# Taking a filter's norm into gate and bias terms on GpSimd, and copying spectral results out on ScalarE

## The chip, the cores and the metric

The kernel runs on one core of a Trainium2 chip. The time is device microseconds from the start to the end of one execution; the figure given is the median of several runs. Engines: PE is TensorE (matmul), PEld its weight load, DVE is VectorE, ACT is ScalarE, POOL is GpSimd, SP is SyncE, which here only issues DMAs. TensorE's clock is granted at one of two levels, 1.2 and 2.4 GHz; the profile shows it as 0.5 and 1.0.

## The reference

One encoder layer on 2048 and 256 tokens: a Hyena mixer of order 2 beside an attention mixer, then a mixture of experts. The part that matters is the long convolution of the Hyena mixer, whose filter is divided by its norm, the sum of its absolute values:

```python
k = k / jnp.sum(jnp.abs(k), axis=0, keepdims=True)
return jnp.fft.rfft(k, axis=0)

def fft_conv(z, kf, bias):
    zf = jnp.fft.rfft(zf32, n=2 * L, axis=1)
    y = jnp.fft.irfft(zf * kf, n=2 * L, axis=1)[:, :L]
    return y + zf32 * bias.astype(jnp.float32)

z = x1.astype(jnp.float32) * fft_conv(v, kf[:, 0], bias[0])
z = x2.astype(jnp.float32) * fft_conv(z, kf[:, 1], bias[1])
```

The norm is one number per channel, so it may be divided out anywhere behind the spectral product.

## The kernel before

After attention the kernel runs, for each of the two orders, a "first stage" and a "spectral stage", and then the merge. The tile `z` (128 x 18 x 1536, f32) stays in SBUF: for each of 18 token tiles it holds `v` (columns 0 to 511) and the two gates `x1`, `x2`. Each stage is a block of its own: all engines meet at its end, so no engine goes on before the slowest.

`first_stage` works over 18 tiles: it makes the filter taps (TensorE `pH`, VectorE L1851), sums and differences of them (GpSimd L1716, L1717), sums their absolute values for the norm (VectorE L1870, into `s["norm"]`), and transforms taps and `z` (TensorE `pA`, `pZ`). In the second order it also closes the first convolution: the last transform goes into `pY`, GpSimd multiplies `z` by the bias (`bias_z`, L1705), VectorE adds (L1858) and multiplies by the gate (L1860). At the end it takes the reciprocal of the norm, 128x512 at a time (L1891).

`spectrum_products` has 38 steps. In step n SP loads rows of both spectra and a table; ScalarE makes the high f16 half of the rows (`prepare`, L2022), VectorE the low half (L2096); TensorE makes the products `pK` (L2057) and `pX` (L2067) of halves and table; ScalarE copies `pX` out (`move_x`, L2029), VectorE multiplies it with `pK` (`multiply`, L2105), TensorE transforms back into `pG` (`backward`, L2077, two steps behind), and VectorE copies that out, times the inverse norm (`move`, L2115); SP stores it, seven steps behind. Rows are prepared two steps ahead. Each engine follows the order in which its function is written: VectorE `multiply(n)`, `prepare(n+2)`, `move(n-2)`; ScalarE `move_x(n)`, `prepare(n+2)`; TensorE `forward(n)`, `backward(n-2)`. `forward(n)` waits for the low halves of step n and for the product of step n-2. The inverse norm is made ahead of the loop (L2130). GpSimd has one small operation in this stage. At step 19 SP loads what the next stage needs, the bias among it.

`merge` closes the second convolution the same way, with `bias_z` on GpSimd (L2282), add and gate on VectorE (L2532, L2534), then normalises (`norm_y`, two scalings, L2542), turns the tile (TensorE L2459) and multiplies by the output weights (TensorE L2496); GpSimd also makes the low half of its result (L2307).

Of the kernel before, what the change touches and what calls it, by code (L numbers as in the profile page):

```python
# [9 lines left out]
ALU = mybir.AluOpType  # L10
# [1588 lines left out]
def first_stage(nc, io, s, order):  # L1599
# [8 lines left out]
    with ExitStack() as ctx:  # L1608
# [7 lines left out]

        w3, decay, negt, bias = (s["ahead"][name] for name in ("w3", "decay", "negt", "bias"))
        fold = sb("fold", [P, 2, 5, P])
# [10 lines left out]
        if closes:  # L1629
            gin, zb, biased_y = sb("gin", [P, GB, 2, DH]), sb("zb", [P, DH]), sb("biased_y", [P, DH])  # L1630
            pY = ps("pY")
            g_in = [sem(f"g_in{n}") for n in range(GB)]
            y_made, biased, closed = sem("y_made"), sem("biased"), sem("closed")
        rest_in, fold_in, zeroed, windows = sem("rest_in"), sem("fold_in"), sem("zeroed"), sem("windows")
# [65 lines left out]
        @block.gpsimd  # L1700
        def _(pool):
            def bias_z(i):
                if i:
                    pool.wait_ge(closed, 2 * (i - 1) + 1)
                pool.tensor_tensor(zb[:, :], s["z"][:, i, 0:DH], bias[:, :], ALU.mult).then_inc(biased, 1)  # L1705

            if closes:
                bias_z(0)
            for i in range(NT):
                if closes and i + 1 < NT:  # L1710
                    bias_z(i + 1)
                pool.wait_ge(tapped, i + 1)
                if i >= RING:
                    pool.wait_ge(a_made, 2 * (i - RING) + 2)
                plus, minus, r = tap[:, i % TAPS, 0, :], tap[:, i % TAPS, 1, :], i % RING
                pool.tensor_tensor(sd[:, r, 0, :], plus, minus, ALU.add).then_inc(mixed, 1)  # L1716
                pool.tensor_tensor(sd[:, r, 1, :], plus, minus, ALU.subtract).then_inc(mixed, 1)  # L1717
# [117 lines left out]
        def _(dve):  # L1835
# [8 lines left out]
            def step(i):  # L1844
# [8 lines left out]
                if closes:  # L1853
                    dve.wait_ge(y_made, i + 1)
                    dve.wait_ge(biased, i + 1)
                    if i:
                        dve.wait_ge(closed, 2 * i)
                    dve.tensor_tensor(biased_y[:, :], pY[:, i % 2, :], zb[:, :], ALU.add).then_inc(closed, 1)  # L1858
                    dve.wait_ge(closed, 2 * i + 1)
                    dve.tensor_tensor(s["z"][:, i, 0:DH], biased_y[:, :], s["z"][:, i, DH:2 * DH], ALU.mult).then_inc(closed, 1)  # L1860
# [48 lines left out]
def spectrum_products(nc, io, s, order):  # L1909
# [12 lines left out]
    with ExitStack() as ctx:  # L1922
# [28 lines left out]
        t_in = [sem(f"t_in{r}") for r in range(TABS)]  # L1951
        ahead_in = sem("ahead_in")
        cross_in, high_made, low_made = sem("cross_in"), sem("high_made"), sem("low_made")
        x_made, x_moved, k_made, multiplied = sem("x_made"), sem("x_moved"), sem("k_made"), sem("multiplied")
        g_made, g_moved, unscaled = sem("g_made"), sem("g_moved"), sem("unscaled")
        g_out = [sem(f"g_out{r}") for r in range(OUTS)]
        src, dst = ([stage_rows(io[x], g) for g in range(2)] for x in ("F", "G"))
# [13 lines left out]
        def _(sp):  # L1971
# [28 lines left out]
            for r in range(OUTS):  # L2000
                sp.wait_ge(g_out[r], 16 * (sum(NB) // OUTS))
            sp.wait_ge(ahead_in, coming)

        @block.gpsimd
        def _(pool):
            pool.memset(mhalf[:, :], -0.5).then_inc(consts, 1)
            pool.wait_ge(consts, 1)
            pool.wait_ge(floored, 1)
            pool.tensor_tensor(scale[:, 0:1], sized_by[:, 0:1], mhalf[:, :], ALU.pow).then_inc(rooted, 1)

        @block.scalar
        def _(act):
# [12 lines left out]
            def move_x(n):  # L2025
# [3 lines left out]
                act.activation(xs[:, n % 2, :], pX[n % 2][:, :], ACT.Copy, scale=TAB_SCALE ** -2).then_inc(x_moved, 1)  # L2029

            act.wait_ge(summed, 1)
            act.activation(each[:, 0:NT], pSum[:, 0:NT], ACT.Copy, accum_out=total[:, 0:1]).then_inc(totalled, 1)
# [3 lines left out]
            for n in range(STEPS):  # L2036
                move_x(n)
                if n + PREP < STEPS:
                    prepare(n + PREP)

        @block.tensor
# [49 lines left out]
        def _(dve):  # L2091
# [15 lines left out]

            def move(n):
                if n < 0 or opens(n):
                    return  # L2110
                c = results[n]
                dve.wait_ge(g_made, n + 1)
                if c >= OUTS:
                    dve.wait_ge(g_out[c % OUTS], 16 * (c // OUTS))
                dve.tensor_tensor(gg[:, c % OUTS, :], pG[c % 2][:, :], inverse[:, place(n)[0], :], ALU.mult).then_inc(g_moved, 1)  # L2115

            dve.wait_ge(totalled, 2)
# [8 lines left out]
            for n in range(PREP):  # L2126
                prepare(n)

            dve.wait_ge(backed, 2)
            dve.tensor_scalar(inverse[:, :, :], s["norm"][:, :, 0, :], back[:, 0:1], back[:, 1:2], ALU.mult, ALU.mult  # L2130
                              ).then_inc(unscaled, 1)
            dve.wait_ge(unscaled, 1)
            for n in range(STEPS):
                multiply(n)
                if n + PREP < STEPS:
                    prepare(n + PREP)
                move(n - LAG)
            for n in range(STEPS - LAG, STEPS):
                move(n)


def merge(nc, io, s):
# [8 lines left out]
    with ExitStack() as ctx:  # L2151
# [15 lines left out]
        ogain, w_sum = s["ahead"]["negt"][:, 0:KD], s["ahead"]["negt"][:, KD:2 * KD]  # L2167
        bias, zb = s["ahead"]["bias"], s["ahead"]["decay"]
        scaled_gain = sb("scaled_gain", [P, KD])
# [31 lines left out]
        x_in = [sem(f"x_in{b}") for b in range(2)]  # L2201
        inverted, chain, biased = sem("inverted"), sem("chain"), sem("biased")
        squared, eps_y, root_y, y_normed = sem("squared"), sem("eps_y"), sem("root_y"), sem("y_normed")
# [67 lines left out]
        def _(pool):  # L2271
# [6 lines left out]

            def bias_z(t):
                if t >= 2:  # L2280
                    pool.wait_ge(chain, 2 * t - 3)
                pool.tensor_tensor(zb[:, t % 2, :], z[:, t, 0:DH], bias[:, :], ALU.mult).then_inc(biased, 1)  # L2282

            def of_y(t):
# [34 lines left out]
            pool.tensor_tensor(w_scale[:, :], w_size[:, :], mhalf[:, 0:1], ALU.pow).then_inc(w_scaled, 1)  # L2319
            bias_z(0)  # L2320
            of_y(0)
            bias_z(1)
            for t in range(NT):
                if t + 1 < NT:
                    of_y(t + 1)
                if t + 2 < NT:
                    bias_z(t + 2)
                if t:
                    low_x(t - 1)
                if t == 0:  # L2330
                    scale_x()
                of_x(t)
# [189 lines left out]
        def _(dve):  # L2522
            def close(t):
# [4 lines left out]
                if t >= 2:  # L2528
                    dve.wait_ge(squared, 2 * t - 2)
                    dve.wait_ge(y_normed, 2 * t - 2)  # L2530
                dve.wait_ge(biased, t + 1)
                dve.tensor_tensor(out, pV[:, :], zb[:, b, :], ALU.add).then_inc(chain, 1)  # L2532
                dve.wait_ge(chain, 2 * t + 1)
# [1060 lines left out]
```

## Time and profile before

| | us |
|---|---|
| median of 3 runs | 2775.66 (2771.51 to 2777.75) |
| the profiled execution | 2790.35 |
| span of its instructions | 2788.6 |
| TensorE busy in the span | 2489.5 (89%) |
| VectorE busy | 1913.8 (69%) |
| ScalarE busy | 1644.2 (59%) |
| GpSimd busy | 1195.0 (43%) |

The stages that the change touches lie between 1388 and 2062 us of the span: the first spectral stage to 1524, the second first stage to 1636, the second spectral stage to 1773, then the merge. A busy share says little there, since several engines are busy most of the time; the views by stretch and the timeline show who waits for whom. TensorE's records are pipelined and overlap, so the time of a step is read from start to start.

### The profile page before, as it was taken

The page shows a single profiled execution, that of the slowest core. Times are in us where ns is not written, and L with a number is a line of the kernel's source. Part 1 is how long each engine was busy: PE and PEld are TensorE (multiplying, and loading weights), DVE is VectorE, ACT ScalarE, POOL GpSimd, SP SyncE. Part 2 cuts the span into 40 slices and gives each one's busy share as a digit, 9 for nine tenths or more (in the row PEclk, how much of TensorE's full clock was granted, in tenths as well). Part 3 has the DMA queues.
Part 4 walks back from the last instruction along what each step waited for, and adds up shares of the span by engine and source line. Part 5 has one row for each costly group of instructions (what it writes and reads, how often), then busy time and mean ns, then how long its engine had stood idle before and what let it go on. Part 6 is the DMA issues. An engine that isn't in the chain of part 4 may idle for free. (4 is left out here: it accounts for less than half of the span.)

```text
span 2788.6 us, 50881 instructions
## 1 busy us (share of the span) xinstructions
PE 2489.5 (89%) x20011; PEld 1381.9 (50%) x20011; DVE 1913.8 (69%) x2602; ACT 1644.2 (59%) x2323; POOL 1195.0 (43%) x1032
## 2 busy tenths in 40 slices
PE   6899999779999999998899989799953799999997
PEld 4455555435555555554333223255432566666664
DVE  5546666447777777776898989666636477777773
ACT  6634444337777777777754755434333567666651
POOL 1234444326666666666600920134411444445531
PEclk9999999859999999998999999899975899999999
DMA  7413334334321111113697779665552999999972
GB/s 188 130 37 132 119 131 154 110 77 145 107 47 40 39 32 40 39 40 114 253 311 266 263 268 318 217 160 164 163 165 84 252 259 265 259 268 273 268 192 55
DMA packets 396905, 449.16 MB, mean 161 GB/s; under 512 B 210142, under 2 KB 275038, under 8 KB 394400
## 3 DMA queue, kind: packets, MB, share of 16 engines
q1 hardware_dynamic: 372624, 373.91, 44.2%
q0 software_dynamic: 12288, 38.05, 5.9%
q10 hardware_dynamic: 11792, 34.41, 3.5%
q8 instruction: 138, 2.26, 0.3%
q14 instruction: 63, 0.52, 0.1%
HBM read 270.60 MB, written 137.91 MB: 146 GB/s over the span
## 5 line engine op out<-in xcount | busy, mean ns | idle before, releaser
L1243 POOL TENSOR_TENSOR at_p<-at_pf,at_p 128x512 f16<-128x512 f32 x325 | 422.0, 1307 | 270.0 <-ACT at_p L1378 269.3
L1500 DVE TENSOR_REDUCE at_mxs<-at_pM 128x1 f32<-128x512 f32 x512 | 327.3, 685 | 158.4 <-PE at_pM L1410 157.1
L1377 ACT ACTIVATE at_pf<-at_pS,at_scale 128x1024 f32<-128x1024 f32 x260 | 289.5, 1114 | 158.6 <-PE at_pS L1438 157.4
L1378 ACT ACTIVATE at_p<-at_pS,at_scale 128x1024 f16<-128x1024 f32 x260 | 287.7, 1106 | 0.0
L1461 PE MATMUL at_pO<-at_vv,at_p 128*128 128x65 f16 x2080 | 222.0, 194 | 2.6 <-POOL at_p L1243 2.5
L1462 PE MATMUL at_pO<-at_vv,at_p 128*128 128x64 f16 x2080 | 221.6, 196 | 0.0
L1464 PE MATMUL at_pO<-at_vv,at_p 128*128 128x65 f16 x2080 | 221.0, 193 | 0.0
L3330 PE MATMUL ex_pG<-ex_x_both,mo_hi 128*128 128x288 f16 x1024 | 192.8, 288 | 26.3 <-DMA ex_x_both<-ex_ys 26.3
L1410 PE MATMUL at_pM<-at_kT,at_qT 96*128 96x512 f16 x512 | 167.7, 396 | 50.7 <-DVE at_mxs L1500 37.9
L1461 PEld LDWEIGHTS at_pO<-at_vv,at_p 128*128 128x128 f16 x2080 | 195.2, 97 | 34.9 <-issue 3.0
L1462 PEld LDWEIGHTS at_pO<-at_vv,at_p 128*128 128x128 f16 x2080 | 195.4, 98 | 31.1 <-issue 1.4
L1436 PE MATMUL at_pS<-at_qT,at_kT 97*128 97x512 f16 (+1 forms) x528 | 202.2, 383 | 3.5 <-DMA at_qT<-at_nmx 2.2
L1437 PE MATMUL at_pS<-at_qT,at_kT 96*128 96x512 f16 (+1 forms) x528 | 201.9, 382 | 0.0
L1438 PE MATMUL at_pS<-at_qT,at_kT 96*128 96x512 f16 (+1 forms) x528 | 200.7, 380 | 0.0
L1464 PEld LDWEIGHTS at_pO<-at_vv,at_p 128*128 128x128 f16 x2080 | 195.1, 100 | 0.0
L3330 PE MATMUL ex_pU<-ex_x_both,mo_hi 128*128 128x288 f16 x1024 | 193.1, 288 | 0.0
L1243 DVE TENSOR_TENSOR at_p<-at_pf,at_p 128x512 f16<-128x512 f32 x195 | 166.8, 856 | 29.8 <-ACT at_p L1378 29.8
L2496 PE MATMUL mg_pU<-z,mg_yT 128*128 128x512 f16 x576 | 172.6, 382 | 6.4 <-DVE mg_yL L2573 5.8
L817 PE MATMUL pj_ps<-pj_xT,pj_wH 128*128 128x512 f16 (+1 forms) x480 | 171.7, 358 | 0.7 <-issue 0.7
L817 PE MATMUL pj_ps<-pj_xL,pj_wH 128*128 128x512 f16 (+1 forms) x480 | 171.7, 358 | 0.0
L817 PE MATMUL pj_ps<-pj_xT,pj_wL 128*128 128x512 f16 (+1 forms) x480 | 171.7, 358 | 0.0
L3330 PE MATMUL ex_pU<-ex_x_both,mo_lo 128*128 128x288 f16 x512 | 147.5, 288 | 0.0
(414 smaller groups left out, 6212.0 us busy)
## 6 DMA issues: line engine op xcount, KB each, us to landing
sp_rows<-s_F SPq DMA_DIRECT2D x76, 512.0 KB, 5.4
s_F<-fs_a SPq DMA_DIRECT2D x72, 512.0 KB, 3.2
mo_raw<-in_w_gate SPq DMA_DIRECT2D x32, 1024.0 KB
mo_raw<-in_w_up SPq DMA_DIRECT2D x32, 1024.0 KB
mo_down<-in_w_down SPq DMA_DIRECT2D x32, 1024.0 KB, 4.9
s_QK<-pj_R ACTq DMA_DIRECT2D x18, 1024.0 KB, 3.9
s_G<-sp_gg SPq DMA_DIRECT2D x72, 256.0 KB, 4.1
sp_tab<-tab_spec SPq DMA_DIRECT2D x76, 224.0 KB, 4.0
```

What stands on the lines that cost most here:

```text
L817: last = pe.matmul(pU[n % 2][:, 0:width], w[ch % 2][:, k, :], x[:, k, t0:t0 + width], start=(k == 0 and w is wH and x is xT), stop=(k == K ...
L1243: eng.tensor_tensor(p2[r][:, half, :], pf[:, r, half, :], p1[r][:, half, :], ALU.subtract).then_inc(own_done if own(g, half) else others_d ...
L1377: act.activation(pf[:, r, :, :], pS[g % 2][:, :, :], ACT.Exp, scale=scale[:, 0:1])
L1378: act.activation(p1[r][:, :, :], pS[g % 2][:, :, :], ACT.Exp, scale=scale[:, 0:1]).then_inc(p_made, 1)
L1436: pe.matmul(out, k1[b][0:QH + 1, keys], q1[b][0:QH + 1, queries], start=True, stop=False)
L1437: pe.matmul(out, k1[b][0:QH, keys], q2[b][0:QH, queries], start=False, stop=False)
L1438: last = pe.matmul(out, k2[b][0:QH, keys], q1[b][0:QH, queries], start=False, stop=True)
L1461: pe.matmul(out, p1[r][:, half, tile], vv[b][:, of_v, 0:VC1], start=first, stop=False, skip_group_check=True)
L1462: pe.matmul(out[:, 1:], p1[r][:, half, tile], vv[b][:, of_v, VC1:], start=False, stop=False, skip_group_check=True)
L1464: last = pe.matmul(out, p2[r][:, half, tile], vv[b][:, of_v, 0:VC1], start=False, stop=close, skip_group_check=True)
L1500: dve.tensor_reduce(mxs[:, j // NC, j % NC:j % NC + 1], pM[j % 2][:, :], AX.X, ALU.max).then_inc(pM_free, 1)
L3330: last = pe.matmul(out[f % 2][:, 0:NTOK], w[b][:, g, k, f * P:(f + 1) * P], x[b][:, k, :], start=(k == 0 and w is hi and x is xT), stop=(k ...
```

## The change

In each spectral stage GpSimd multiplies the gate of this order by the inverse norm, in place, for all 18 tiles; then it multiplies the reciprocal of the inverse norm by the bias (two operations), and `z` by that, in place, for all 18 tiles. VectorE makes that reciprocal (128x1024) behind step 1 of its loop, where the inverse norm is now made too. The result of a spectral step is copied out by ScalarE without a factor, behind `prepare(n+2)` in its queue, instead of by VectorE. With that, `bias_z` goes from the first stage and from the merge, where VectorE adds `z` itself. GpSimd waits in the spectral stage for the bias to be loaded (`ahead_in`).

```diff
@@ first_stage, gpsimd
-            def bias_z(i):
-                if i:
-                    pool.wait_ge(closed, 2 * (i - 1) + 1)
-                pool.tensor_tensor(zb[:, :], s["z"][:, i, 0:DH], bias[:, :], ALU.mult).then_inc(biased, 1)
...
@@ first_stage, vector
-                    dve.tensor_tensor(biased_y[:, :], pY[:, i % 2, :], zb[:, :], ALU.add).then_inc(closed, 1)
+                    dve.tensor_tensor(biased_y[:, :], pY[:, i % 2, :], s["z"][:, i, 0:DH], ALU.add).then_inc(closed, 1)
@@ spectrum_products
+        AHEAD = 16 * (7, 3)[order]
+        of_bias = s["norm"][:, :, 1, :]
@@ spectrum_products, gpsimd
+            pool.wait_ge(unscaled, 2)
+            for i in range(NT):
+                gate = s["z"][:, i, (1 + order) * DH:(2 + order) * DH]
+                pool.tensor_tensor(gate, gate, inverse[:, group_of(i), :], ALU.mult).then_inc(gated, 1)
+            pool.wait_ge(ahead_in, AHEAD)
+            for g in range(2):
+                pool.tensor_tensor(of_bias[:, g, :], of_bias[:, g, :], s["ahead"]["bias"][:, :], ALU.mult).then_inc(weighted, 1)
+            for i in range(NT):
+                now = s["z"][:, i, 0:DH]
+                pool.wait_ge(weighted, group_of(i) + 1)
+                pool.tensor_tensor(now, now, of_bias[:, group_of(i), :], ALU.mult).then_inc(biased, 1)
+            pool.wait_ge(gated, NT)
+            pool.wait_ge(biased, NT)
@@ spectrum_products, scalar
+            def move(n):
+                if n < 0 or opens(n):
+                    return
+                c = results[n]
+                act.wait_ge(g_made, n + 1)
+                if c >= OUTS:
+                    act.wait_ge(g_out[c % OUTS], 16 * (c // OUTS))
+                act.activation(gg[:, c % OUTS, :], pG[c % 2][:, :], ACT.Copy).then_inc(g_moved, 1)
...
+                move(n - LAG)
@@ spectrum_products, vector
-                dve.tensor_tensor(gg[:, c % OUTS, :], pG[c % 2][:, :], inverse[:, place(n)[0], :], ALU.mult).then_inc(g_moved, 1)
...
             for n in range(STEPS):
                 multiply(n)
                 if n + PREP < STEPS:
                     prepare(n + PREP)
-                move(n - LAG)
+                if n == 1:
+                    dve.wait_ge(backed, 2)
+                    dve.tensor_scalar(inverse[:, :, :], s["norm"][:, :, 0, :], back[:, 0:1], back[:, 1:2], ALU.mult, ALU.mult
+                                      ).then_inc(unscaled, 1)
+                    dve.wait_ge(unscaled, 1)
+                    dve.reciprocal(of_bias, inverse[:, :, :]).then_inc(unscaled, 1)
@@ merge, gpsimd
-                pool.tensor_tensor(zb[:, t % 2, :], z[:, t, 0:DH], bias[:, :], ALU.mult).then_inc(biased, 1)
@@ merge, vector
-                dve.tensor_tensor(out, pV[:, :], zb[:, b, :], ALU.add).then_inc(chain, 1)
+                dve.tensor_tensor(out, pV[:, :], z[:, t, 0:DH], ALU.add).then_inc(chain, 1)
```

## Rows read from the trace of the kernel before

**Rows 1.** Windows of 50 us: busy of PE, PEld, DVE, ACT, POOL; clock, DMA share, GB/s.

```profile
1400.00:1450.00 50.00, 50.00 (x290) 19.20 (x291) 48.68 (x62) 27.82 (x47) 0.00 (x0) 1.00 0.88 291
...
1550.00:1600.00 50.00, 48.70 (x150) 14.47 (x148) 46.40 (x49) 40.83 (x66) 48.84 (x29) 0.97 0.86 297
```

**Rows 2.** Timeline, first spectral stage: start, length, engine, line, operation, [idle before].

```profile
1400.77 1.40 DVE L2096 SCALAR_TENSOR_TENSOR sp_low<-sp_rows,sp_scale,sp_high 128x512 f16<-128x512 f32 x2
...
1402.09 1.22 DVE L2105 TENSOR_TENSOR sp_pk<-sp_pK,sp_xs 128x1024 f32<-128x1024 f32 x1
...
1402.40 0.41 PE L2057 MATMUL sp_pK<-sp_high,sp_tab 64*64 64x512 f16 x4
...
1403.23 1.40 DVE L2096 SCALAR_TENSOR_TENSOR sp_low<-sp_rows,sp_scale,sp_high 128x512 f16<-128x512 f32 x2
...
1405.64 0.41 PE L2057 MATMUL sp_pK<-sp_high,sp_tab 64*64 64x512 f16 x4
...
1407.18 0.69 DVE L2115 TENSOR_TENSOR sp_gg<-sp_pG,sp_inverse 128x512 f32<-128x512 f32 x1
...
1408.88 0.41 PE L2057 MATMUL sp_pK<-sp_high,sp_tab 64*64 64x512 f16 x4
```

**Rows 3.** Five lines of the kernel: count, ns min/median/max, first and last start.

```profile
L2115 DVE TENSOR_TENSOR sp_gg<-sp_pG,sp_inverse x72: 681/684/692, 1407.2 to 1769.1; 128x512 f32<-128x512 f32 x72
...
L2029 ACT ACTIVATE sp_xs<-sp_pX x76: 575/597/599, 1396.4 to 1764.0; 128x512 f32<-128x512 f32 x76
...
L2096 DVE SCALAR_TENSOR_TENSOR sp_low<-sp_rows,sp_scale,sp_high x152: 740/744/752, 1392.1 to 1760.0; 128x512 f16<-128x512 f32 x152
...
L1891 DVE RECIPROCAL hy_norm<-fs_pH x4: 3294/3321/3348, 1380.2 to 1632.5; 128x512 f32<-128x512 f32 x4
...
L2130 DVE TENSOR_SCALAR sp_inverse<-hy_norm,sp_back x2: 805/806/807, 1396.2 to 1645.6; 128x1024 f32<-128x1024 f32 x2
```

**Rows 4.** Windows of 1 us around the start of the first spectral stage.

```profile
1381.00:1382.00 1.00, 0.72 (x2) 0.00 (x0) 1.00 (x1) 0.00 (x0) 0.00 (x0) 1.00 0.54 205
...
1385.00:1386.00 1.00, 0.00 (x0) 0.00 (x0) 1.00 (x1) 0.00 (x0) 0.00 (x0) 0.83 0.00 0
...
1393.00:1394.00 1.00, 0.97 (x12) 0.43 (x12) 0.55 (x1) 0.00 (x0) 0.00 (x0) 0.50 1.05 403
...
1395.00:1396.00 1.00, 1.00 (x4) 0.31 (x3) 1.00 (x2) 0.49 (x1) 0.00 (x0) 0.55 1.07 425
```

**Rows 5.** Timeline of the second first stage, GpSimd, then VectorE.

```profile
1544.40 1.27 POOL L1717 TENSOR_TENSOR fs_sd<-fs_tap 128x512 f32<-128x512 f32 x1
1545.63 1.73 POOL L1705 TENSOR_TENSOR fs_zb<-z,ahead_bias 128x512 f32<-128x512 f32 x1
...
1549.56 1.26 POOL L1717 TENSOR_TENSOR fs_sd<-fs_tap 128x512 f32<-128x512 f32 x1
...
1545.06 1.16 DVE L1860 TENSOR_TENSOR z<-fs_biased_y,z 128x512 f32<-128x512 f32 x1
...
1549.51 0.68 DVE L1858 TENSOR_TENSOR fs_biased_y<-fs_pY,fs_zb 128x512 f32<-128x512 f32 x1
```

**Rows 6.** Timeline: two operations of the attention stage, three of the merge.

```profile
1045.41 0.69 DVE L1243 TENSOR_TENSOR at_p<-at_pf,at_p 128x512 f16<-128x512 f32 x1 [0.43 <-ACT at_p L1378]
...
1045.45 1.66 POOL L1243 TENSOR_TENSOR at_p<-at_pf,at_p 128x512 f16<-128x512 f32 x1 [1.31 <-ACT at_p L1378]
...
1858.66 3.75 DVE L2542 TENSOR_SCALAR mg_yn<-mg_y,mg_ry 128x512 f32<-128x512 f32 x2 [0.87 <-POOL mg_ry L2291]
...
1858.60 1.26 POOL L2282 TENSOR_TENSOR ahead_decay<-z,ahead_bias 128x512 f32<-128x512 f32 x1
1859.82 2.31 POOL L2307 TENSOR_TENSOR hy_norm<-mg_xn,hy_norm 128x1024 f16<-128x1024 f32 x1
```

**Rows 7.** Timeline of TensorE: late in the second first stage, early in the merge.

```profile
1621.81 1.13 PE L1796 MATMUL fs_pZ<-z,hy_first 64*128 64x512 f32 x4 [1.26 <-DVE fs_a L1878]
...
1786.47 1.94 PE L2459 MATMUL mg_pY<-mg_eye,mg_yn 128*128 128x128 f32 x8 [6.70 <-DVE mg_yn L2542]
```

More of the change, by code:

```diff
@@ L1615, in first_stage @@
         sem = semaphores(nc, ctx, f"fs{order}_")
-        w3, decay, negt, bias = (s["ahead"][name] for name in ("w3", "decay", "negt", "bias"))
+        w3, decay, negt = (s["ahead"][name] for name in ("w3", "decay", "negt"))
         fold = sb("fold", [P, 2, 5, P])
@@ L1629, in first_stage @@
         if closes:
-            gin, zb, biased_y = sb("gin", [P, GB, 2, DH]), sb("zb", [P, DH]), sb("biased_y", [P, DH])
+            gin, biased_y = sb("gin", [P, GB, 2, DH]), sb("biased_y", [P, DH])
             pY = ps("pY")
             g_in = [sem(f"g_in{n}") for n in range(GB)]
-            y_made, biased, closed = sem("y_made"), sem("biased"), sem("closed")
+            y_made, closed = sem("y_made"), sem("closed")
         rest_in, fold_in, zeroed, windows = sem("rest_in"), sem("fold_in"), sem("zeroed"), sem("windows")
@@ L1701, in _ @@
         def _(pool):
-            def bias_z(i):
-                if i:
-                    pool.wait_ge(closed, 2 * (i - 1) + 1)
-                pool.tensor_tensor(zb[:, :], s["z"][:, i, 0:DH], bias[:, :], ALU.mult).then_inc(biased, 1)
-            if closes:
-                bias_z(0)
             for i in range(NT):
-                if closes and i + 1 < NT:
-                    bias_z(i + 1)
                 pool.wait_ge(tapped, i + 1)
@@ L1854, in step @@
                     dve.wait_ge(y_made, i + 1)
-                    dve.wait_ge(biased, i + 1)
                     if i:
                         dve.wait_ge(closed, 2 * i)
-                    dve.tensor_tensor(biased_y[:, :], pY[:, i % 2, :], zb[:, :], ALU.add).then_inc(closed, 1)
+                    dve.tensor_tensor(biased_y[:, :], pY[:, i % 2, :], s["z"][:, i, 0:DH], ALU.add).then_inc(closed, 1)
                     dve.wait_ge(closed, 2 * i + 1)
@@ L1955, in spectrum_products @@
         g_made, g_moved, unscaled = sem("g_made"), sem("g_moved"), sem("unscaled")
+        weighted, biased, gated = sem("weighted"), sem("biased"), sem("gated")
+        of_bias = s["norm"][:, :, 1, :]
         g_out = [sem(f"g_out{r}") for r in range(OUTS)]
@@ L2001, in _ @@
                 sp.wait_ge(g_out[r], 16 * (sum(NB) // OUTS))
-            sp.wait_ge(ahead_in, coming)
+            assert coming == AHEAD
+            sp.wait_ge(ahead_in, AHEAD)
         @block.gpsimd
@@ L2039, in _ @@
                     prepare(n + PREP)
+                move(n - LAG)
+            for n in range(STEPS - LAG, STEPS):
+                move(n)
         @block.tensor
@@ L2106, in multiply @@
                                   ).then_inc(multiplied, 1)
[L2108 to L2114, printed above, removed]
-                dve.tensor_tensor(gg[:, c % OUTS, :], pG[c % 2][:, :], inverse[:, place(n)[0], :], ALU.mult).then_inc(g_moved, 1)
             dve.wait_ge(totalled, 2)
@@ L2127, in _ @@
                 prepare(n)
[L2129 to L2132, printed above, removed]
             for n in range(STEPS):
@@ L2136, in _ @@
                     prepare(n + PREP)
-                move(n - LAG)
-            for n in range(STEPS - LAG, STEPS):
-                move(n)
+                if n == 1:
[4 more added lines that the diff above has]
+                    dve.reciprocal(of_bias, inverse[:, :, :]).then_inc(unscaled, 1)
 def merge(nc, io, s):
@@ L2167, in merge @@
         ogain, w_sum = s["ahead"]["negt"][:, 0:KD], s["ahead"]["negt"][:, KD:2 * KD]
-        bias, zb = s["ahead"]["bias"], s["ahead"]["decay"]
         scaled_gain = sb("scaled_gain", [P, KD])
@@ L2201, in merge @@
         x_in = [sem(f"x_in{b}") for b in range(2)]
-        inverted, chain, biased = sem("inverted"), sem("chain"), sem("biased")
+        inverted, chain = sem("inverted"), sem("chain")
         squared, eps_y, root_y, y_normed = sem("squared"), sem("eps_y"), sem("root_y"), sem("y_normed")
@@ L2277, in _ @@
             pool.wait_ge(consts, 4)
-            def bias_z(t):
-                if t >= 2:
-                    pool.wait_ge(chain, 2 * t - 3)
-                pool.tensor_tensor(zb[:, t % 2, :], z[:, t, 0:DH], bias[:, :], ALU.mult).then_inc(biased, 1)
             def of_y(t):
@@ L2319, in _ @@
             pool.tensor_tensor(w_scale[:, :], w_size[:, :], mhalf[:, 0:1], ALU.pow).then_inc(w_scaled, 1)
-            bias_z(0)
             of_y(0)
-            bias_z(1)
             for t in range(NT):
@@ L2325, in _ @@
                     of_y(t + 1)
-                if t + 2 < NT:
-                    bias_z(t + 2)
                 if t:
@@ L2530, in close @@
                     dve.wait_ge(y_normed, 2 * t - 2)
-                dve.wait_ge(biased, t + 1)
-                dve.tensor_tensor(out, pV[:, :], zb[:, b, :], ALU.add).then_inc(chain, 1)
+                dve.tensor_tensor(out, pV[:, :], z[:, t, 0:DH], ALU.add).then_inc(chain, 1)
                 dve.wait_ge(chain, 2 * t + 1)
```

## The prediction

> **What bounds the kernel now.** I first read the windows of 50 us over the stretch that the diff touches [rows 1]. In the first spectral stage TensorE is busy for 50.00 of 50 us at full clock; VectorE is close behind (48.68), ScalarE is at 27.82 and GpSimd does nothing at all. In the second first stage TensorE has 48.70, GpSimd 48.84 and VectorE 46.40. So in both stages an engine that the change relieves sits within 4% of TensorE, and the reader has to find out which of them sets the pace.
>
> The timeline of the first steps tells it [rows 2]. A step begins with the first L2057 product: 1402.40, 1405.64, 1408.88, so 3.24 us. The step that starts at 1402.40 and ends at 1405.64 contains no `sp_gg` copy, since VectorE makes its first one at 1407.18. It takes 3.24 us like the next one, which has it. Without that copy VectorE needs, from one start to the next, 1.14 us for the product (1402.09 to 1403.23) and 1.40 us for the two low halves, together some 2.55 us a step. TensorE sets 3.24 us; VectorE merely happens to fit. The low half for which the product of 1405.64 waits was ready at 1403.23 + 0.74 = 1403.97 (a low half takes 744 ns, [rows 3]): VectorE was 1.7 us early.
>
> **The change part by part.**
>
> *The copy of the result goes from VectorE to ScalarE.* 36 copies a stage, 684 ns on VectorE; ScalarE's nearest row, its copy of another PSUM tile of that size, is 597 ns [rows 3]. VectorE falls to 2.55 us a step. ScalarE comes to about 1.8 + 0.6 = 2.4 us (27.82 us over the 15.4 steps of the window, plus 0.6). Both stay under 3.24 us, so the copies saved are worth nothing and those added cost nothing. ScalarE's copy stands behind the next high halves in its queue and waits for a product that TensorE makes before the one for which ScalarE waits next, so no wait is queued behind another. If this cover were gone, it would be 0.6 us a step.
>
> *The inverse and a new reciprocal stand in VectorE's queue after step 1.* The inverse (0.81 us [rows 3]) stood ahead of the loop before. The reciprocal covers 128x1024 elements; the trace has it for 128x512 at 3.32 us [rows 3], so two of these less a little fixed cost: 6.5 us. VectorE reaches them when the two low halves that start at 1400.77 are done [rows 2], at 1402.17, and is free at about 1409.5. Then come the product of step 2 (1.14 us) and the first low half of step 4 (0.74 us): 1411.4. TensorE wants that half at 1405.64, so it stands for about 5.8 us: 7.4 us of delay less the 1.7 us that VectorE was early. Nothing else covers this; TensorE has products for steps 2 and 3 only. And since TensorE sets the pace afterwards, the loss is never made up. The four rows of it read PSUM and the new one reads SBUF; were it half as long for that, the loss would be about 2.6 us, on the way to rival D.
>
> An idle stretch of this length also costs clock. At the end of the first stage TensorE stops at 1381.7 and its granted clock falls from 1.00 to 0.50 (2.4 to 1.2 GHz) within the row of 1385 [rows 4]; it starts anew in the row of 1393 and has the full clock back late in the row of 1395. That is 2.9 us at half speed, a loss of 1.45 us. With 5.8 us of idleness I expect the same here: 5.8 + 1.45, and 0.2 for the second low half behind a GpSimd step: 7.4 us a stage, with 5.8 as the lower end.
>
> *38 GpSimd products a stage in place: 18 on the gate, 2 on the bias, 18 on z.* Undisturbed, one costs 1.27 us (the product that starts at 1544.40 in [rows 5]). They start when the reciprocal ends; the second lot waits for the bias, which SP loads at its step 19 of 38. A stage is 38 x 3.24 = 123 us, and 20 products of even 1.8 us are 36 us, so GpSimd ends long before the stage does and its length is not on the path. What it does to VectorE is. In the second first stage both engines add or multiply two SBUF tiles [rows 5]: VectorE's `z` product starts at 1545.06, while GpSimd's L1717 runs until 1545.67, and takes 1.16 us; GpSimd's L1705 starts at 1545.63 while VectorE is still at it, and takes 1.73 us instead of 1.27. They don't share, they take turns. The low halves of the spectral stage read two SBUF tiles too (`sp_rows` and `sp_high`), so they will take turns with the new products; the product from PSUM will not.
>
> What happens when both want to go on: in the merge two VectorE scalings follow one another, a GpSimd product runs, and another one is queued behind it [rows 6]. The pair takes 3.75 us: the first waits for the running product, then GpSimd's next (1859.82) goes ahead of the second. So they alternate. For one step of the spectral stage that gives, with what [rows 5] show of such turns: a low half, 0.74 us; GpSimd's product, which was waiting, until 1.14 us later (as from the end of `z` at 1546.22 to that of L1705 at 1547.36); the second low half, some 0.6 us after that (0.55 from the end of L1717 to that of `z`, a little more for the longer low half); then the product from PSUM beside the second GpSimd product, and 1.06 us until VectorE's next low half starts (1.14 us less the 0.08 us by which a start overlaps the end before it). The sum is 3.5 us against 3.24: 0.27 us lost a step, two GpSimd products a step. The 18 gates cover 9 steps, all of which count as VectorE comes out of the reciprocal late: 9 x 0.27 less some 0.6 us that VectorE gains while TensorE restarts at half speed, 1.8 us. The 20 products of the second lot cover 10 steps, 2.7 us, and I allow 0.5 us until the two fall into step; VectorE goes into it with the 1.7 us of [rows 2] in hand, so 1.5 us is left. Together 3.3 us a stage, between 0 (VectorE's two low halves go together) and 5.
>
> *The second first stage loses its 18 `zb` products, the merge its 18.* In the first stage GpSimd and VectorE fall behind TensorE only at the end, where TensorE waits 1.26 us for VectorE's `fs_a` [rows 7], held up by two turns of GpSimd: 1.0 us gained, at most 2. In the merge TensorE's first transposes wait for the first scaled tile (6.70 us of waiting, [rows 7]), and a `zb` product runs against that pair of scalings: 1.0 us gained, 0 to 1.3. In later tiles it is hidden: TensorE works through without that wait.
>
> **Sum.** Two stages x (7.4 + 3.3) = 21.4 us, less 1.0 and 1.0: +19.4 us. The profiled execution (2790.35 us, span 2788.6 us) is 0.5% above the median of the runs shown; I add the sum to the median, 2775.66 + 19.4 = 2795 us.
>
> **The rivals.**
>
> *B, three GpSimd products a step.* The price of 3.5 us rests on VectorE's low half starting just before GpSimd's next product. In the first stage VectorE's operation after the 1.14 us starts at 1549.51 and GpSimd's at 1549.56 [rows 5]; in the attention stage VectorE starts at 1045.41, GpSimd at 1045.45, VectorE is done in 0.69 us and GpSimd only after 1.66 us [rows 6]. So 40 ns ahead is enough, but 40 ns is all. If GpSimd is first, three of its products fit into a step: 1.27 + 1.73 + 1.73, less some overlap, 4.65 us, so 1.4 us lost on 6 and 6.7 steps. That is 17.8 us, less the same 0.6 and 1.7 us in hand 15.5 us, 12.2 us a stage more than I take: 2795 + 24 = 2819 us. The Trainium skill (SBUF — State Buffer, section Who interferes with whom) says that the order of issue decides who blocks, for a whole instruction; by that the whole of B hangs on those 40 ns, and the two rows just named agree with it.
>
> *C, faster: copying from PSUM was the limit.* VectorE, at 97%, would set the 3.24 us, and TensorE would only fill its waits, since the ends of its records are modelled. Then the 68 steps that have a copy and are not at a stage's ends fall to VectorE's new 2.55 us: 68 x 0.69 = 47 us gained against 21.4 lost, 2775.66 - 47 + 21.4 - 2 = 2748 us. It outweighs the loss from 0.3 us a step on. Against it: the step without the copy takes 3.24 us too. The Trainium skill (TensorEngine Tiling (Array Packing), section PSUM Bottleneck) advises sharing the copies out of PSUM between ScalarE and VectorE; here, with TensorE at 50.00 of 50 us, the rows speak against a gain from it.
>
> *D, no change: the stall is short.* If the reciprocal took 0.8 us like the inverse, TensorE would not wait, and turns cost 0 to 2 us: 2775 us. Against it: 3.32 us for half of it in four cases.
>
> **How the numbers follow.** Forecast 0.82, B 0.08, C 0.05, D 0.05. The forecast's own bounds are 2 x 5.8 less 3.3 and less 0.4 of tail, +8, to 2 x (7.9 + 5) with no gain, +26; with 3 us for the spread of the runs below it and some for B above, 2782 to 2809 us holds 8 in 10; B, C and D lie outside. Within 0.2% (5.5 us, about what a measurement of this kernel can tell from no change) fall D and what lies between it and the forecast, a reciprocal of half the length. Faster 0.05, same 0.07, slower 0.88.
>
> **What would show it.** Right: in each spectral stage one wait of TensorE of 5 to 6 us for `sp_low`, about 12 us in, with a clock of 0.5 behind it; `sp_low` at 1.2 us or more for half the stage, GpSimd's products at 1.7 us; steps of 3.5 us while they run and 3.24 us else; the copies on ScalarE at 0.6 us. Wrong: steps under 3.2 us (C), steps of 4.6 us (B), a reciprocal under 3 us (D), or TensorE waiting for ScalarE's `sp_xs`.

## The result, and the profile after

The changed kernel takes 2817.21 us (median of 4 runs, 2812.97 to 2823.43); the kernel before, run beside it, takes 2776.70 us. The ratio is 1.0139, 95% interval 1.0096 to 1.0182: slower, as forecast, but by 40 us instead of 19. The predicted range ended at 2809 us. The time is close to that of rival B, 2819 us.

Single executions of this kernel differ by 10 us and more in stages that the change does not touch: what lies ahead of the first spectral stage took 1378 to 1393 us in the nine that were profiled. So the stages are compared by themselves below: from the first `pK` product of a spectral stage to the first matmul of the stage behind it, and so on, read from the starts of TensorE's records in the timeline of one execution.

| us, in the profiled execution | 1st spectral stage | 2nd first stage | 2nd spectral stage | merge, to its first `mg_pU` |
|---|---|---|---|---|
| before | 131.71 | 117.45 | 132.11 | 17.87 |
| after | 151.99 | 118.93 | 150.96 | 16.68 |
| difference | +20.28 | +1.48 | +18.85 | -1.19 |

The sum is +39.4 us: the loss of the medians to within about 1 us, and nearly all of it in the two spectral stages. The windows of 50 us of the kernel after (columns as in [rows 1]; the third window covers 39 us) show where in the stage it lies:

```profile
1400.00:1450.00 50.00, 38.71 (x220) 14.53 (x221) 47.21 (x39) 26.44 (x47) 27.53 (x18) 0.97 0.69 215
1450.00:1500.00 50.00, 43.32 (x256) 16.34 (x249) 45.31 (x40) 30.41 (x53) 30.74 (x20) 1.00 0.88 289
1500.00:1539.00 39.00, 35.54 (x192) 13.74 (x188) 23.62 (x28) 21.59 (x37) 0.00 (x0) 1.00 0.63 220
```

TensorE had 50.00 of 50 us in [rows 1]; now it has 38.71 and 43.32 while GpSimd is at work (27.53 for the 18 gate products, 30.74 for the 20 of the second lot), and 35.54 of 39 at the end of the stage, when GpSimd has stopped, as in the kernel before (35.44 of the same last stretch). VectorE looks as busy as before, at 47.21, though it has lost its copies: 4.3 us of that are the rest of the reciprocal (until 1404.32), and another part of what is recorded as busy is now waiting within an instruction.

**The stall.** VectorE's timeline of the kernel after (start, length, engine, line), and TensorE's first product behind it:

```profile
1396.93 0.81 DVE L2145 TENSOR_SCALAR sp_inverse<-hy_norm,sp_back 128x1024 f32<-128x1024 f32 x1
1397.77 6.55 DVE L2148 RECIPROCAL hy_norm<-sp_inverse 128x1024 f32<-128x1024 f32 x1
1404.24 1.16 DVE L2124 TENSOR_TENSOR sp_pk<-sp_pK,sp_xs 128x1024 f32<-128x1024 f32 x1
...
1406.32 0.64 PE L2076 MATMUL sp_pK<-sp_high,sp_tab 64*64 64x512 f16 x4 [5.77 <-DVE sp_low L2115]
```

And the windows of 1 us around it, columns as in [rows 4]:

```profile
1405.00:1406.00 1.00, 0.00 (x0) 0.00 (x0) 1.00 (x2) 0.00 (x0) 1.00 (x2) 0.99 0.00 0
1406.00:1407.00 1.00, 0.68 (x8) 0.43 (x12) 1.00 (x2) 0.00 (x0) 1.00 (x1) 0.50 0.00 0
...
1409.00:1410.00 1.00, 1.00 (x3) 0.59 (x3) 1.00 (x2) 0.55 (x2) 1.00 (x2) 0.80 0.82 127
```

This part went as worked out: a reciprocal of 6.55 us (forecast 6.5), a wait of TensorE of 5.77 us (5.8), and then a granted clock of 0.50, back to full within the row of 1409.

**The turns.** The same view, two moments later in that stage. In the first, GpSimd goes ahead; in the second, from 1468.01 on, VectorE does:

```profile
1410.71 1.75 DVE L2115 SCALAR_TENSOR_TENSOR sp_low<-sp_rows,sp_scale,sp_high 128x512 f16<-128x512 f32 x1
...
1411.88 1.72 POOL L2007 TENSOR_TENSOR z<-z,sp_inverse 128x512 f32<-128x512 f32 x1
1412.39 1.21 DVE L2124 TENSOR_TENSOR sp_pk<-sp_pK,sp_xs 128x1024 f32<-128x1024 f32 x1
...
1413.52 1.85 DVE L2115 SCALAR_TENSOR_TENSOR sp_low<-sp_rows,sp_scale,sp_high 128x512 f16<-128x512 f32 x1
1413.56 1.27 POOL L2007 TENSOR_TENSOR z<-z,sp_inverse 128x512 f32<-128x512 f32 x1
...
1414.79 1.72 POOL L2007 TENSOR_TENSOR z<-z,sp_inverse 128x512 f32<-128x512 f32 x1
1415.30 1.75 DVE L2115 SCALAR_TENSOR_TENSOR sp_low<-sp_rows,sp_scale,sp_high 128x512 f16<-128x512 f32 x1
...
1416.98 1.21 DVE L2124 TENSOR_TENSOR sp_pk<-sp_pK,sp_xs 128x1024 f32<-128x1024 f32 x1
...
1417.11 0.39 PE L2086 MATMUL sp_pX<-sp_high,sp_tab 128*128 128x512 f16 x1 [0.79 <-DVE sp_low L2115]
...
1468.01 1.21 DVE L2124 TENSOR_TENSOR sp_pk<-sp_pK,sp_xs 128x1024 f32<-128x1024 f32 x1
...
1469.15 0.74 DVE L2115 SCALAR_TENSOR_TENSOR sp_low<-sp_rows,sp_scale,sp_high 128x512 f16<-128x512 f32 x1
1469.19 1.83 POOL L2014 TENSOR_TENSOR z<-z,hy_norm 128x512 f32<-128x512 f32 x1
...
1469.81 1.75 DVE L2115 SCALAR_TENSOR_TENSOR sp_low<-sp_rows,sp_scale,sp_high 128x512 f16<-128x512 f32 x1
...
1471.48 1.21 DVE L2124 TENSOR_TENSOR sp_pk<-sp_pK,sp_xs 128x1024 f32<-128x1024 f32 x1
```

At 1413.52 VectorE's low half is recorded 40 ns ahead of GpSimd's product; yet the product takes its undisturbed 1.27 us, and the low half 1.85 instead of 0.74. The second low half then waits for the next product. From one product from PSUM to the next it is 1416.98 - 1412.39 = 4.59 us, with three GpSimd products in it. At 1469.15 the two starts lie 40 ns apart as well, and there VectorE goes ahead (0.74 against 1.83): two products, 1471.48 - 1468.01 = 3.47 us. Call it a meeting when a low half and a GpSimd product come up together like this behind the product from PSUM. There are 24 in the two stages. VectorE's recorded start leads by 32 to 47 ns in all of them; GpSimd goes first in 19, VectorE in 5.

What the starts don't show, the ends of the operations ahead do. VectorE's product from PSUM ends at 1412.39 + 1.21 = 1413.60, GpSimd's product at 1411.88 + 1.72 = 1413.60. Both became free to run at the same moment, when the low half before them ended (1410.71 + 1.75 = 1412.46), and both need 1.14 us from there. So it is a tie, to within 7 ns in all 24 meetings.

### The profile page after: what moved, and what is told of

Same layout as the page of the kernel before. It is cut to its first block and busy times, and to the rows that moved or that the text cites. A ratio compares the mean times of both kernels' runs of the same rounds, so it can differ in the third digit from the quotient of the medians.

```text
span 2816.4 us, 50908 instructions
## 1 busy us (share of the span) xinstructions
PE 2486.3 (88%) x20011; PEld 1379.7 (49%) x20011; DVE 1915.3 (68%) x2532; ACT 1681.8 (60%) x2395; POOL 1249.1 (44%) x1072
## 5 line engine op out<-in xcount | busy, mean ns | idle before, releaser
L2115 DVE SCALAR_TENSOR_TENSOR sp_low<-sp_rows,sp_scale,sp_high 128x512 f16<-128x512 f32 x152 | 156.4, 1068 | 10.0 <-ACT sp_high L2029 10.0
```

## The experiments

All edits are to the changed kernel, unless the kernel before is named. Each table row gives the stages as above, and the median and its ratio to the kernel before run beside it, where it was timed more than once; a single execution is given for completeness and not compared.

| run | 1st spectral | 2nd first | 2nd spectral | merge start | median, us | ratio (95%) |
|---|---|---|---|---|---|---|
| e1, no long reciprocal | 144.79 | 117.59 | 144.88 | 16.43 | 2806.94 | 1.0089 (1.0060 to 1.0119) |
| e2, products paced | 138.56 | 118.23 | 139.31 | 16.32 | 2801.49 | 1.0068 (1.0048 to 1.0088) |
| e3, tiny operation ahead | 142.70 | 118.20 | 142.27 | 17.02 | 2806.90 | 1.0105 (1.0064 to 1.0147) |
| e4, products of 480 columns | 151.12 | 118.64 | 150.93 | 16.45 | 2835.22, one run | |
| e5, e1 and e2 together | 131.13 | 118.97 | 132.32 | 15.90 | 2784.60 | 1.0017 (0.9998 to 1.0036) |
| e6, before without `zb` | 131.80 | 118.09 | 132.23 | 17.09 | 2790.41, one run | |
| e7, before with ScalarE's copy | 131.90 | 117.81 | 132.38 | 17.14 | 2794.29, one run | |

**e1: the long reciprocal goes.** The sum of absolute values stands in PSUM at the end of the first stage anyway; it is kept, and scaled.

```diff
@@ first_stage, scalar, at the end
+            act.wait_ge(topped, 2)
+            act.wait_ge(normed, 2)
+            act.activation(s["norm"][:, 1, 1, :], pH[:, 1, :], ACT.Copy).then_inc(kept, 1)
+            act.wait_ge(inverted, 1)
+            act.activation(s["norm"][:, 0, 1, :], pH[:, 0, :], ACT.Copy).then_inc(kept, 1)
...
@@ spectrum_products, vector, behind step 1
-                    dve.wait_ge(unscaled, 1)
-                    dve.reciprocal(of_bias, inverse[:, :, :]).then_inc(unscaled, 1)
+                    dve.tensor_scalar(of_bias, of_bias, scale[:, 0:1], scale[:, 1:2], ALU.mult, ALU.mult).then_inc(unscaled, 1)
```

> The changed kernel without its long reciprocal: ScalarE copies the sum of absolute values out of PSUM at the end of the first stage (two copies, beside VectorE's reciprocals there), and VectorE makes the second factor from it with one scaling of about 0.81 us. GpSimd's products stay as they are. Theory T (the loss has two parts that add up: a stall of 7.4 us a stage behind the reciprocal, and the turns with GpSimd, about 12.5 us a stage): the wait of 5.77 us and the slow clock behind it go, steps of 4.6 us stay; 2817.2 - 2 x 7.4 = 2802 us. Rival S (the two parts cover one another, since VectorE is late for GpSimd's sake anyway while the first products run): at most 2 us a stage come back, 2813 us or more.

TensorE's waits in the first spectral stage of e1 (line, what it waited for, us in total, times, longest):

```profile
PE sp_pX L2095 <- DVE sp_low L2124: 8.4, 13, 0.8
PE sp_pK L2085 <- DVE sp_low L2124: 6.1, 2, 5.0
PE sp_pK L2085 <- issue: 4.1, 9, 0.8
```

And the line of the new scaling (count, ns min/median/max):

```profile
L2156 DVE TENSOR_SCALAR hy_norm<-hy_norm,sp_scale x2: 803/806/809, 1400.3 to 1663.0; 128x1024 f32<-128x1024 f32 x2
```

The scaling takes 0.81 us. The 6.1 us are two waits at the start of the stage, and the kernel before has them too (6.3 us in two). The wait of 5.77 us is gone, and what is left is short, 0.8 us at a time: 8.4 us for `sp_low` and 4.1 us at "issue", where the profile shows nothing that is waited for; together 12.5 us, which come with the turns. The stages are 7.20 and 6.08 us shorter than in the changed kernel, and 13.1 and 12.8 us longer than before. So stall and turns add up (theory T; rival S allowed 2 us a stage at most), and the turns alone cost 13 us a stage, not 3.3. The median, 2806.94 us, lies above the 2802 expected, with 2802 inside its interval. The meetings are as close as before: GpSimd goes first in 17 of 22.

**e2: one product a step.** Each GpSimd product waits for the second low half of a further step, and so starts beside VectorE's product from PSUM.

```diff
@@ spectrum_products, gpsimd
+                pool.wait_ge(low_made, min(2 * (i + 5), 2 * STEPS))
                 pool.tensor_tensor(gate, gate, inverse[:, group_of(i), :], ALU.mult).then_inc(gated, 1)
...
+                pool.wait_ge(low_made, min(2 * (NT + g + 5), 2 * STEPS))
                 pool.tensor_tensor(of_bias[:, g, :], of_bias[:, g, :], s["ahead"]["bias"][:, :], ALU.mult).then_inc(weighted, 1)
...
+                pool.wait_ge(low_made, min(2 * (NT + 2 + i + 5), 2 * STEPS))
                 pool.tensor_tensor(now, now, of_bias[:, group_of(i), :], ALU.mult).then_inc(biased, 1)
```

> The changed kernel with its reciprocal, but each GpSimd product waits until VectorE has made the second low half of one more step, so that it runs beside the product from PSUM, one a step. Theory T: no turns; low halves 0.74 us, GpSimd's products 1.27 us, steps 3.24 us; the stall of 5.8 us stays. 2817.2 - 2 x 12.5 = 2792 us. Rival L (what VectorE loses goes with the amount of GpSimd's work, whoever goes first): the products are as many and as long, so the sum of lost time stays near 12.5 us a stage, spread over more steps: 2810 us or more.

Two lines of e2 (count, ns min/median/max):

```profile
L2118 DVE SCALAR_TENSOR_TENSOR sp_low<-sp_rows,sp_scale,sp_high x152: 737/744/915, 1382.8 to 1765.5; 128x512 f16<-128x512 f32 x152
...
L2008 POOL TENSOR_TENSOR z<-z,sp_inverse x36: 1265/1271/1277, 1403.0 to 1714.0; 128x512 f32<-128x512 f32 x36
```

Its timeline in one step:

```profile
1415.46 1.27 POOL L2008 TENSOR_TENSOR z<-z,sp_inverse 128x512 f32<-128x512 f32 x1 [1.97 <-DVE sp_low L2118]
...
1416.08 1.23 DVE L2127 TENSOR_TENSOR sp_pk<-sp_pK,sp_xs 128x1024 f32<-128x1024 f32 x1 [0.70 <-issue]
...
1417.22 0.74 DVE L2118 SCALAR_TENSOR_TENSOR sp_low<-sp_rows,sp_scale,sp_high 128x512 f16<-128x512 f32 x1
```

The same gate products, all 36 of them, now take 1.27 us each, the low halves 0.74 (four of 152 take 0.85 to 0.92), and neither waits for the other's whole instruction, although GpSimd's product runs beside VectorE's from 1416.08 to 1416.73. So it is not the amount of GpSimd's work that costs (rival L falls), but where it meets a low half. The stages are 6.85 and 7.20 us longer than before: that is the stall, forecast at 7.4. The median was expected at 2792 us and is 2801.49; the stages, the merge among them, account for +13.3 us over the kernel before, the lower end of the interval (1.0048 x 2779.02 us, or 13.3 us). What the medians show beyond that is not in the stages that were changed, and is not explained here.

**e3: GpSimd a little late.** A fill of one column stands ahead of each product; the work is the same.

```diff
+                pool.memset(pause[:, i:i + 1], 0.0)
                 pool.tensor_tensor(gate, gate, inverse[:, group_of(i), :], ALU.mult).then_inc(gated, 1)
...
```

> The changed kernel with one more, tiny GpSimd operation (a fill of one column) ahead of each of its 36 long products a stage. Theory T (VectorE's product from PSUM and GpSimd's product are released together, and whose operation ends a few ns earlier goes next): GpSimd is now always late, VectorE's first low half goes ahead, two products a step, steps of 3.5 us in place of 4.6; 19 steps x 0.25 = 4.8 us a stage instead of 12.5, so 2817.2 - 15.4 = 2802 us. Rival L (GpSimd's work alone counts): more work on GpSimd, 2817 us or a little more.

One step of its timeline:

```profile
1412.00 1.69 POOL L2009 TENSOR_TENSOR z<-z,sp_inverse 128x512 f32<-128x512 f32 x1
1412.48 1.21 DVE L2127 TENSOR_TENSOR sp_pk<-sp_pK,sp_xs 128x1024 f32<-128x1024 f32 x1
...
1413.61 0.73 DVE L2118 SCALAR_TENSOR_TENSOR sp_low<-sp_rows,sp_scale,sp_high 128x512 f16<-128x512 f32 x1
1413.63 0.10 POOL L2008 MEMSET sp_pause<- 128x1 f32 x1
1413.68 1.80 POOL L2009 TENSOR_TENSOR z<-z,sp_inverse 128x512 f32<-128x512 f32 x1
```

GpSimd's operation ahead of the long product now ends at 1413.63 + 0.10 = 1413.73, 40 ns behind VectorE's at 1413.69, and VectorE goes first: in 32 of 32 meetings, in steps of 3.47 us. More work on GpSimd makes each stage about 9 us shorter than in the changed kernel (142.70 and 142.27). Less the stall of e2, the turns cost 4.1 and 3.0 us here: that is near the 3.3 us that the prediction took. The median, 2806.90 us, could not have told the theories apart: its interval, 2797 to 2820 us, holds both 2802 and 2817.

**e4: GpSimd a little early.** The products are narrower by 32 columns.

```diff
-                pool.tensor_tensor(gate, gate, inverse[:, group_of(i), :], ALU.mult).then_inc(gated, 1)
+                pool.tensor_tensor(gate[:, 0:480], gate[:, 0:480], inverse[:, group_of(i), 0:480], ALU.mult).then_inc(gated, 1)
...
```

> The changed kernel with GpSimd's 36 long products a stage cut to 480 of 512 columns; the last 32 channels of gate and z stay without their factor. Less work, each product some 75 ns shorter. Theory T: GpSimd now ends ahead of VectorE's product in every step, so it goes first in every step and three of its products fit into each; no step of 3.5 us is left, all 12.7 steps with products take 4.4 to 4.5 us, 15 us lost a stage instead of 12.5. The spectral stages, 152.0 and 151.0 us long in the changed kernel, become 1 to 4 us longer, though the work shrinks. Rival L: a sixteenth less is lost, so each stage is about 0.8 us shorter.

One step of its timeline:

```profile
1412.43 1.65 POOL L2007 TENSOR_TENSOR z<-z,sp_inverse 128x480 f32<-128x480 f32 x1
1412.94 1.21 DVE L2124 TENSOR_TENSOR sp_pk<-sp_pK,sp_xs 128x1024 f32<-128x1024 f32 x1
...
1414.04 1.20 POOL L2007 TENSOR_TENSOR z<-z,sp_inverse 128x480 f32<-128x480 f32 x1
1414.08 1.71 DVE L2115 SCALAR_TENSOR_TENSOR sp_low<-sp_rows,sp_scale,sp_high 128x512 f16<-128x512 f32 x1
```

GpSimd's product ends at 1414.08, 70 ns ahead of VectorE's at 1414.15, and GpSimd goes first in 21 of 21 meetings, three products a step. That part came as expected. The length did not: the first stage is 0.9 us shorter than in the changed kernel and the second as long, where 1 to 4 us more were expected. A step with three products of this width takes 4.37 us (from 1414.08 to the next such start at 1418.45), just under the 4.4 to 4.5 expected, and there are 21 such steps in the two stages, where the expectation had counted 25. Who goes first in these meetings bears out theory T; by the length alone rival L (0.8 us shorter) fits no worse.

**e5: both repairs.** e1 and e2 together, with the bias loaded at step 2 instead of 19, under a semaphore of its own.

```diff
@@ spectrum_products, sync
+                if n == 2:
+                    load_bias(sp, io, s["ahead"], order, bias_in)
```

> The changed kernel with both repairs: no long reciprocal (the kept sum and one scaling, as in the first run of this study) and each GpSimd product waiting for the second low half of one more step; SP loads the bias at step 2 instead of step 19, so that the second lot of products follows the first without a pause. Theory T: the spectral stages come back to their length before (131.7 and 132.1 us from the first pK product to the next stage's first matmul), low halves 0.74 us, no wait of 5.8 us; what is left of the change is the merge's start, 1.2 us shorter. So 1 us below the kernel before, 2776 to 2778 us, within what can be told from no change. Rival P (something else in the change costs too, ScalarE's copies or the many waits of GpSimd): stages of 134 us or more, 2782 us or more.

TensorE's only waits in the first spectral stage of e5:

```profile
PE sp_pK L2090 <- DVE sp_low L2129: 6.1, 2, 5.4
```

And the line of its low halves:

```profile
L2129 DVE SCALAR_TENSOR_TENSOR sp_low<-sp_rows,sp_scale,sp_high x152: 737/744/920, 1385.6 to 1754.6; 128x512 f16<-128x512 f32 x152
```

The two waits are those at the start of the stage. The spectral stages are back at 131.13 and 132.32 us, so the loss in them was stall and turns, and the stages of 134 us or more of rival P did not come. The median, 2784.60 us, lies above the 2776 to 2778 that were expected, and would fit rival P's 2782 or more; with an interval of 0.9998 to 1.0036 it can't be told from the kernel before, and the stages, 0.8 us shorter together than before, show nothing of it. By the two ratios it beats the changed kernel by 1.2%; it doesn't beat the kernel before.

**e6 and e7: two parts of the change, alone, in the kernel before.**

```diff
@@ e6: first_stage and merge, vector (bias_z taken out of GpSimd)
-                    dve.tensor_tensor(biased_y[:, :], pY[:, i % 2, :], zb[:, :], ALU.add).then_inc(closed, 1)
+                    dve.tensor_tensor(biased_y[:, :], pY[:, i % 2, :], s["z"][:, i, 0:DH], ALU.add).then_inc(closed, 1)
@@ e7: spectrum_products, move(n) in ScalarE's queue instead of VectorE's
-                dve.tensor_tensor(gg[:, c % OUTS, :], pG[c % 2][:, :], inverse[:, place(n)[0], :], ALU.mult).then_inc(g_moved, 1)
+                act.activation(gg[:, c % OUTS, :], pG[c % 2][:, :], ACT.Copy).then_inc(g_moved, 1)
```

> The kernel before, with the bias products alone taken out of the first stage and the merge (VectorE adds z itself); the spectral stages stay as they were, and z is added without the bias. The prediction's step: 1.0 us gained in the second first stage (117.45 us before, from its first matmul to the first pK product of the stage behind it) and 1.0 at the merge's start (17.87 us from its first matmul to the first mg_pU). Rival W (the second first stage waits for the load of fs_gin, not for GpSimd): 117 to 119 us there, no gain; the merge's start 16.4 to 17.0 in both cases.

> The kernel before, with the copy of the spectral results alone moved from VectorE to ScalarE, in the place that it has in the changed kernel; it drops the factor (inverse norm), which nothing else applies. Theory T: TensorE sets the step, VectorE and ScalarE have room: steps of 3.24 us, stages of 131.7 and 132.1 us as before, within 0.5 us. Rival C (VectorE's copies from PSUM set the pace before): steps of 2.6 us and stages some 20 us shorter. Rival Q (ScalarE's copy holds up the high halves or xs queued behind it): stages longer by 0.2 us a step, 7 us or more.

TensorE's waits of e6 in the second first stage:

```profile
PE fs_pY L1774 <- DMA fs_gin<-s_G: 7.0, 6, 1.7
...
PE fs_pZ L1787 <- DVE fs_a L1868: 1.0, 1, 1.0
```

The windows of e7, over the stretch of [rows 1]:

```profile
1400.00:1450.00 50.00, 50.00 (x298) 19.11 (x291) 40.60 (x49) 34.76 (x61) 0.00 (x0) 1.00 0.88 292
```

In e6 the second first stage takes 118.09 us, no less than before: TensorE waits for the loads of `fs_gin` in six places, and for `fs_a` as before (rival W). Its merge starts after 17.09 us, just above the 16.4 to 17.0 expected. In e7 VectorE falls from 48.68 to 40.60 us and ScalarE rises to 34.76, TensorE stays at 50.00, and the stages at 131.90 and 132.38 (theory T): the copy, in its new place, costs and gains nothing that these executions show.

## Why the prediction was right or wrong

- *The copies: right.* ScalarE makes them in 0.596 us (forecast 0.6); e7 shows no gain of the stage, so rival C is out, and with it the thought that VectorE at 97% was a limit.
- *The reciprocal and the clock: right in size.* 7.4 us a stage forecast; 6.85 and 7.20 measured by e2. Rival D falls with the 6.55 us.
- *The turns: this step failed.* The mechanism is the one described: low halves and GpSimd's products block each other for whole instructions, the product from PSUM is not blocked. The Trainium skill (SBUF — State Buffer, section Who interferes with whom) says the same, that a VectorE instruction contends by its second SBUF input and one with at most one does not, outside VectorE's two-port modes; e2 agrees, with 1.23 and 1.27 us for two that overlap. What failed is the term of 3.3 us a stage, and behind it the choice between the forecast and rival B, given 0.82 and 0.08: "40 ns ahead is enough". With VectorE first in all meetings (e3) the turns cost 4.1 and 3.0 us, near the 3.3 us taken; with GpSimd first in 17 of 22 they cost 13 (e1), where B had 15.5. The two rows behind the choice did not bear it. At 1549.51 in [rows 5] VectorE's operation reads `fs_pY`, which is in PSUM: it takes no turns at all, and both it and GpSimd's took their undisturbed times, 0.68 and 1.26 us. At 1045.41 in [rows 6] VectorE does go first, but GpSimd had stood still for 1.31 us; so it is, for 0.20 us or more, in all 90 pairs of the attention stage of that kind. In the spectral stage GpSimd goes from product to product. A record of an engine at work begins before its operation ahead has ended (1413.52 against 1413.60 for VectorE), so a start that leads by 40 ns does not say who is free first. The rows of the kernel before held no meeting of two engines both at work and level; the working itself did, had it been carried on: a product from PSUM of 1.14 us and a GpSimd product that ends 1.14 us after the same release.
- *The order.* By the ends of the operations ahead GpSimd went first in all 21 meetings in which it was 57 to 75 ns early (e4), and VectorE in all 32 in which GpSimd was 32 to 45 ns late (e3). Within 7 ns, as in the changed kernel, either went first, and what decides there stays open. The Trainium skill (SBUF — State Buffer, section Who interferes with whom) says that whoever issues first gets the shared pair of ports for the whole instruction. The 53 meetings of e3 and e4 agree if issue means the moment at which an engine is free; if it meant the recorded start, 19 of the 24 meetings of the changed kernel would not. The forecast should have been a tie with two prices, with most weight on neither.
- *The second first stage: this step failed too.* 1.0 us gained was forecast, +1.48 measured. The size of that is within what the executions differ by: without the `zb` products the stage takes 117.59 to 118.97 us in seven of them, with them 117.45 and 117.81 (before, e7). But none of the seven lies below the kernel before. The wait for `fs_a` is still there, 1.51 us against the 1.26 of [rows 7], so the `zb` product was not its cause. VectorE's timeline of the kernel after, with TensorE's wait at its end:

```profile
1633.34 1.22 DVE L1875 TENSOR_REDUCE hy_sizes<-hy_norm 128x2 f32<-128x1024 f32 x1
1634.47 1.21 DVE L1842 SCALAR_TENSOR_TENSOR fs_tap<-fs_win,fs_pH 128x1024 f32<-128x1024 f32 x1
1635.60 0.68 DVE L1848 TENSOR_TENSOR fs_biased_y<-fs_pY,z 128x512 f32<-128x512 f32 x1
1636.32 1.26 DVE L1850 TENSOR_TENSOR z<-fs_biased_y,z 128x512 f32<-128x512 f32 x1
1637.50 0.68 DVE L1868 COPY fs_a<-fs_pZ 128x512 f32<-128x512 f32 x1
...
1638.23 1.13 PE L1787 MATMUL fs_pZ<-z,hy_first 64*128 64x512 f32 x4 [1.51 <-DVE fs_a L1868]
```

VectorE goes from one operation to the next without a pause, and the reduction of 1.22 us, which comes once in this place, stands ahead of all of them; that it is the cause of the wait is read from this order and was not tried. GpSimd still takes a turn there as well: the product into `z` takes 1.26 us, against 0.69 us where nothing holds it up, beside GpSimd's L1707 (1635.76 to 1637.03). Over the 18 tiles its median rises from 1.04 us before to 1.26, in e6 as well: VectorE gains nothing there from a GpSimd with less to do. Elsewhere in the stage TensorE waits for `fs_gin` (7.0 us in 7 places after, 5.7 in 3 before).

- *The merge: right in what it names.* VectorE's first pair of scalings takes 1.48 and 0.47 us before, the first of them against a `zb` product. The timeline of the kernel before, then after:

```profile
1784.38 1.26 POOL L2282 TENSOR_TENSOR ahead_decay<-z,ahead_bias 128x512 f32<-128x512 f32 x1
1784.45 1.48 DVE L2542 TENSOR_SCALAR mg_yn<-mg_y,mg_ry 128x512 f32<-128x512 f32 x1 [1.53 <-POOL mg_ry L2291]
...
1819.35 0.49 DVE L2540 TENSOR_SCALAR mg_yn<-mg_y,mg_ry 128x512 f32<-128x512 f32 x1 [1.53 <-POOL mg_ry L2294]
...
1819.75 0.48 DVE L2540 TENSOR_SCALAR mg_yn<-mg_y,mg_ry 128x512 f32<-128x512 f32 x1
...
1820.38 1.94 PE L2458 MATMUL mg_pY<-mg_eye,mg_yn 128*128 128x128 f32 x8 [5.54 <-DVE mg_yn L2540]
```

The pair is 1.0 us shorter, as forecast; TensorE's wait falls from 6.70 [rows 7] to 5.54 us. The stage as a whole bears it out less well: this start takes 17.14 us in e7, which keeps the `zb` products, and 17.09 in e6, which drops them, so it differs by 0.7 to 1.2 us between executions of the same instructions.

The sum by stages: 14.05 us for the stall (14.8 forecast), 39.13 - 14.05 = 25.1 for the turns (6.6), +1.5 in the first stage (-1.0), -1.2 in the merge (-1.0). So the turns, 12.5 us a stage where 3.3 were taken, are nearly the whole miss, and rival B's price of 15.5 us was 3 us too high. The lower end of the range does not follow from its terms: 2775.66 + 8 - 3 is 2781 us, not 2782; nothing hangs on it here.

## What to carry to other kernels

Where in a loop VectorE reads two SBUF tiles and GpSimd reads SBUF too, write down what each does from the moment at which one releases the other: if they come back level, who goes first is open; the two outcomes may differ threefold in price (4 against 13 us a stage here), and a forecast must carry both. A semaphore that starts the GpSimd operation beside a VectorE operation that reads PSUM removes the question, as e2 and e5 did at no cost in work. And before a long operation is put into the queue of an engine that feeds the critical one, look for its input in another form: the sum whose reciprocal took 6.55 us stood in PSUM already.

## What the runs showed of the hardware that was not expected

- A recorded start is not the moment of the claim: in the 24 meetings of the changed kernel VectorE is recorded as starting its next operation 74 to 78 ns before its operation ahead ends, GpSimd 31 to 47 ns. Where those ends lay 32 ns or more apart (e3, e4), the order of the turns followed them in 53 of 53 meetings; within 7 ns it followed neither the ends nor the starts.
- One more operation of 0.10 us ahead of each GpSimd product made the spectral stages 9 us shorter, and a sixteenth less work on GpSimd made them 0.9 and 0.0 us shorter (e3, e4).
